# A host-transposed x, norms spread by GpSimd, and convolution taps that read PSUM in a hybrid decoder layer

### What is the reference?

```python
h = rmsnorm(x, g_pre_mix) * (1 + scale_m) + shift_m
proj = h @ w_in
xc, z, b_lg, a_lg, q_b, k_b, v_b = jnp.split(proj, [o1, o2, o3, o4, o5, o6], axis=-1)
xp = jnp.concatenate([jnp.zeros((b, CONV_WIDTH - 1, CONV_CH), dt), xc], axis=1)
xconv = jax.nn.silu(sum(xp[:, i:i + t] * conv_w[i] for i in range(CONV_WIDTH)))   # CONV_WIDTH = 4
qa, ka, va = jnp.split(xconv, 3, axis=-1)
...                                                    # l2norms, beta, decay
o_a, new_ssm = gated_delta_rule(qa, ka, va, beta, g, s0, chunk)
```

### What was edited?

The host also lays x out as blocks of [128 of the 1024 columns, column group, 256 rows]. The kernel loads it straight into `x_turned`, and the rows are loaded besides for the square sums alone. TensorE spreads the two columns of norms over 128 partitions (`rrms_rows`, in bank PB), ScalarE copies them to SBUF, GpSimd scales x by them in four parts (`xscale`), ScalarE modulates in place, and GpSimd splits. Bank PX goes; the chunks have three banks. ScalarE's copy of a chunk applies the first tap, VectorE's other three taps read the chunk from PSUM, and TensorE may sum chunk n once chunk n-3 has been convolved.

```diff
 def front_plan():
             put(n0 - 3 + tt, "xsquare", b, tt)
-            put(n0 - 2 + tt, "xscale", b, tt)
-            put(n0 + 2 * tt, "xturn", b, tt, 0)
-            put(n0 + 2 * tt + 1, "xturn", b, tt, 1)
+        put(n0 - 1, "rrms_rows", b)
+        for i in range(QX):                      # QX = 4
+            put(n0 + i, "xscale", b, i)
+            put(n0 + i + 1, "modulate", b, i)
...
-        xb = m.sb("chunk_read", [P, 2, BT])
-        yb = m.sb("chunk_convolved", [P, 2, OWN])
+        yb = m.sb("chunk_convolved", [P, PROJ, OWN])   # PROJ = 3
-        pp = m.ps("proj_ps", [P, 2, 512])
+        pp = m.ps("proj_ps", [P, PROJ, 512])
...
 sync:
                     if b > 1:
-                        sp.wait_ge(full["PX"], nth["PX"]["xturn", b - 1, tt, 1] + 1)
+                        sp.wait_ge(s_ss, NO * (b - 2) + tt + 1)
                     sp.dma_start(xt[:, tt], io["x"][t * P:(t + 1) * P, :]).then_inc(s_x[tt], 16)
+                def load_turned(b, i):
+                    sp.wait_ge(s_hl, 4 * (b - 1) + i + 1 if b > 1 else 4)
+                    sp.dma_start(xin[:, 2 * i:2 * i + 2, :], io["x_turned"][b, :, 2 * i:2 * i + 2, :]).then_inc(s_xi[i], 16)
 tensor:
-                    if n >= 2:
-                        pe.wait_ge(s_ev, n - 1)
+                    if n >= PROJ:
+                        pe.wait_ge(s_ev, n - PROJ + 1)
+                        pe.wait_ge(s_y, convs(n - PROJ + 1))
...
-                def xturn(b, tt, half):
-                    out = claim("PX", "xturn", b, tt, half)
-                    pe.wait_ge(s_xn, NO * (b - 1) + tt + 1)
-                    for c in range(4):
-                        last = tr(out[:, c * P:(c + 1) * P], xt[:, tt, (4 * half + c) * P:(4 * half + c + 1) * P], ident[:])
+                def rrms_rows(b):
+                    out = claim("PB", "rrms_rows", b)
+                    pe.wait_ge(s_rr, NO * b)
+                    for tt in range(NO):
+                        last = mm(out[:, BA + tt * P:BA + tt * P + P], rr[:, tt:tt + 1].broadcast_to([P, P]), ident[:], start=True, stop=True)
 scalar:
-                        ins = a.mul(xb[:, q, 0:width_of(b)], src[:, 0:width_of(b)], by)
+                        if kind == "conv":
+                            ins = a.activation(yb[:, q], src[:, 1:1 + OWN], ACT.Copy, scale=k["taps"][:, c:c + 1])
+                        else:
+                            ins = a.mul(yb[:, q], src[:, LEAD:LEAD + OWN], by)
...
-                def xscale(b, tt):
-                    a.activation(xt[:, tt], xt[:, tt], ACT.Copy, scale=rr[:, tt:tt + 1]).then_inc(s_xn, 1)
+                def rrms_rows(b):
+                    a.copy(rrb[:], src[:, BA:BA + OWN]).then_inc(read["PB"], 1)
+                def modulate(b, i):
+                    act.wait_ge(s_xn, QX * (b - 1) + i + 1)
+                    for kk in (2 * i, 2 * i + 1):
+                        last = shift_scale(kk, slice(0, OWN))
+                    last.then_inc(s_xm, 1)
 vector:
-                        for t in range(CW):
-                            src = xb[:, q, t + 1:t + 1 + OWN]
-                            if t == 0:
-                                ins = v.tensor_scalar(yb[:, q], src, tap, None, ALU.mult)
-                            else:
-                                ins = v.scalar_tensor_tensor(yb[:, q], src, tap, yb[:, q], ALU.mult, ALU.add)
+                        for t in range(1, CW):
+                            v.scalar_tensor_tensor(yb[:, q], pp[:, q, t + 1:t + 1 + OWN], k["taps"][:, t * CC + c:t * CC + c + 1], yb[:, q],
+                                                   ALU.mult, ALU.add).then_inc(s_tap if t < CW - 1 else s_y, 1)
 gpsimd:
+                def xscale(b, i):
+                    pool.wait_ge(read["PB"], nth["PB"]["rrms_rows", b] + 1)
+                    pool.wait_ge(s_xi[i], 16 * b)
+                    at = xin[:, 2 * i:2 * i + 2, :]
+                    g.tensor_tensor(at, at, rrb[:].unsqueeze(1).broadcast_to([P, 2, OWN]), ALU.mult).then_inc(s_xn, 1)
 host:
+        own["x_turned"] = np.ascontiguousarray(own["x_prompt"].reshape(NBLK, OWN, KD, P).transpose(0, 3, 2, 1))
```

More of the change, by code:

```diff
@@ L233, in evac @@
                     src = pt[:, i % 2].rearrange("p a (b t) -> p (a b) t", t=P)[:, :, 0:n]
-                    dst = k["xsT"][:] if t == 2 else k["xnT"][:, :, t * P:(t + 1) * P]
+                    dst = k["xsT"][:] if t == 2 else k["x_turned"][:, :, t * P:(t + 1) * P]
                     a.copy(dst, src).then_inc(s_ev, 1)
@@ L373 @@
 INVERT_BY_CHUNK = 7
+QX = 4
+PROJ = 3
 def front_plan():
@@ L420, in front_plan @@
     put(FIRST[LASTB] + SLOTS + HA + 3, "qsum", LASTB)
-    order = ("split", "mod_turn", "cumsum", "krows", "y16", "y32", "y64", "z64", "chain", "mt", "kfactors", "ba", "ba_turn", "z32", "xsquare", "xscale", "xturn", "spread", "wu",
+    order = ("split", "mod_turn", "cumsum", "krows", "y16", "y32", "y64", "z64", "chain", "mt", "kfactors", "ba", "ba_turn", "z32", "xsquare", "rrms_rows", "xscale", "modulate", "spread", "wu",
              "ksum", "gram", "mod", "z16", "turn")
@@ L442, in front @@
         whi, wlo = (m.sb(x, [P, SLOTS, KD, P], FR) for x in ("w_in_hi", "w_in_lo"))
-        hf = m.sb("h_slice", [P, 2, 4, P])
         hhi = m.sb("h_hi", [P, 2, KD, BT], FR)
@@ L454, in front @@
         sqs = m.sb("chunk_squares", [P, HA, OWN])
-        xb = m.sb("chunk_read", [P, 2, BT])
-        yb = m.sb("chunk_convolved", [P, 2, OWN])
+        yb = m.sb("chunk_convolved", [P, PROJ, OWN])
         tb = m.sb("chunk_tanh", [P, 2, OWN])
         xt = k["x_tiles"]
-        sq = m.sb("x_squares", [P, D], BF)
+        xin = k["x_turned"]
+        rrb = m.sb("x_rrms_rows", [P, OWN])
         ss, ms, rr = (m.sb(x, [P, NO]) for x in ("x_sumsq", "x_meansq", "x_rrms"))
@@ L478, in front @@
         kv, kvb, al, state = k["kv"], k["kvb"], k["al"], k["state"]
-        pp = m.ps("proj_ps", [P, 2, 512])
+        pp = m.ps("proj_ps", [P, PROJ, 512])
         BA = 512 - OWN - NS
-        BANKS = ("PX", "PB", "G0", "G1", "G2", "G3")
+        BANKS = ("PB", "G0", "G1", "G2", "G3")
         ps = {x: m.ps("front_ps_" + x, [P, 512]) for x in BANKS}
         plan = front_plan()
-        USES = {"xturn": ("PX",), "ba": ("PB",), "ba_turn": ("PB",), "mod": ("PB",), "mod_turn": ("PB",), "cumsum": ("PB",), "krows": ("PB",), "qrows": ("PB",), "ksum": ("PB",), "qsum": ("PB",), "spread": ("G0",), "gram": ("G2", "G3"),
+        USES = {"rrms_rows": ("PB",), "ba": ("PB",), "ba_turn": ("PB",), "mod": ("PB",), "mod_turn": ("PB",), "cumsum": ("PB",), "krows": ("PB",), "qrows": ("PB",), "ksum": ("PB",), "qsum": ("PB",), "spread": ("G0",), "gram": ("G2", "G3"),
                 "y16": ("G2",), "z16": ("G3",), "y32": ("G2",), "z32": ("G3",), "y64": ("G2",), "z64": ("G3",),
@@ L499, in front @@
         s_mm, s_ev, s_tap, s_y, s_th, s_so, s_sqr = (m.sem(x) for x in (
-            "chunk_summed", "chunk_evacuated", "tap_added", "chunk_conv_done", "chunk_tanh_done", "chunk_out_done", "chunk_squared"))
+            "chunk_summed", "chunk_read_by_act", "tap_added", "chunk_conv_done", "chunk_tanh_done", "chunk_out_done", "chunk_squared"))
         s_x = [m.sem(f"x_loaded_{p}") for p in range(NO)]
-        s_ss, s_ms, s_rr, s_xn = m.sem("x_sumsq_done"), m.sem("x_meansq_done"), m.sem("x_rrms_done"), m.sem("x_normed_done")
+        s_ss, s_ms, s_rr = m.sem("x_sumsq_done"), m.sem("x_meansq_done"), m.sem("x_rrms_done")
+        s_xi = [m.sem(f"x_turned_loaded_{i}") for i in range(QX)]
+        s_xn, s_xm = m.sem("x_normed_done"), m.sem("x_modulated")
         s_xf = m.sem("X_of_32_placed")
@@ L599, in _ @@
                     split(j)
+                for i in range(QX):
+                    load_turned(1, i)
                 sp.wait_ge(s_xz, 32)
@@ L605, in _ @@
                         mod(*args)
-                    elif task == "xturn" and args[2] == 1 and args[0] + 1 < NBLK:
+                    elif task == "xsquare" and args[0] + 1 < NBLK:
                         load_x(args[0] + 1, args[1])
+                    elif task == "modulate" and args[0] + 1 < NBLK:
+                        load_turned(args[0] + 1, args[1])
                     elif task == "blocks":
@@ L631, in chunk @@
                     b, j = CHUNKS[n]
-                    q, width, slot = n % 2, width_of(b), j % SLOTS
+                    q, width, slot = n % PROJ, width_of(b), j % SLOTS
                     pe.wait_ge(s_lo, j + 1)
-                    if n >= 2:
-                        pe.wait_ge(s_ev, n - 1)
+                    if n >= PROJ:
+                        pe.wait_ge(s_ev, n - PROJ + 1)
+                        pe.wait_ge(s_y, convs(n - PROJ + 1))
                     if n == FIRST[b]:
@@ L640, in chunk @@
                     for kk in range(KD):
-                        if n == FIRST[b] and kk % 4 == 0:
-                            pe.wait_ge(s_hl, 4 * b + 3 + kk // 4)
+                        if n == FIRST[b] and b == 0 and kk % 4 == 0:
+                            pe.wait_ge(s_hl, 3 + kk // 4)
```

(103 more changed lines are left out.)

### Where does the old version spend its time?

One profiled execution on the slowest core, in us unless ns is written; L12 is line 12 of the kernel. 1 busy time (PEld: TensorE's weight loads), 2 busy tenths in 40 slices (PEclk: granted clock), 3 DMA queues, 4 the chain that ended last, 5 costly groups with the idle time before them and its releaser, 6 DMA issues. The chain is left out here.

```text
span 909.6 us, 20781 instructions; the slowest of 8 cores (898.6 to 909.6 us)
## 1 busy us (share of the span) xinstructions
PE 801.3 (88%) x8334; PEld 726.4 (80%) x8334; DVE 539.3 (59%) x1462; ACT 443.2 (49%) x1063; POOL 89.2 (10%) x112
## 2 busy tenths in 40 slices
PE   3737888898999999999997989789797999999996
PEld 1437887898998988898886979566594999999994
DVE  2147666665766768577775742464456777754443
ACT  2077464653646556563653532265444566643331
POOL 3004131311113111210000000000000000000000
PEclk9568899989999999999997999889998999999998
DMA  8744323203132120202234310557674356555521
GB/s 251 217 119 121 98 74 65 74 8 86 48 68 71 17 53 25 45 2 43 52 83 99 94 19 2 153 163 208 166 212 140 117 182 181 187 193 168 179 93 48
DMA packets 142898, 96.08 MB, mean 106 GB/s; under 512 B 48493, under 2 KB 134810, under 8 KB 142802
## 3 DMA queue, kind: packets, MB, share of 16 engines
q1 hardware_dynamic: 142802, 94.74, 37.4%
HBM read 87.20 MB, written 7.39 MB: 104 GB/s over the span
## 5 line engine op out<-in xcount | busy, mean ns | idle before, releaser
L95 PE MATMUL proj_ps<-h_hi,w_in_hi 128*128 128x260 f32 (+1 forms) x640 | 194.3, 304 | 13.4 <-DVE h_lo L1284 12.1
L96 PE MATMUL proj_ps<-h_lo,w_in_hi 128*128 128x260 f32 (+1 forms) x640 | 185.7, 290 | 1.2 <-issue 1.2
L97 PE MATMUL proj_ps<-h_hi,w_in_lo 128*128 128x260 f32 (+1 forms) x640 | 184.7, 289 | 0.0
L95 PEld LDWEIGHTS proj_ps<-h_hi,w_in_hi 128*128 128x128 f32 x640 | 125.6, 196 | 16.7 <-issue 14.1
L96 PEld LDWEIGHTS proj_ps<-h_lo,w_in_hi 128*128 128x128 f32 x640 | 125.4, 196 | 1.9 <-issue 1.4
L97 PEld LDWEIGHTS proj_ps<-h_hi,w_in_lo 128*128 128x128 f32 x640 | 125.0, 195 | 0.0
L2562 DVE TENSOR_TENSOR w_lo<-w_raw,w_hi 128x1024 fp32r<-128x1024 f32 x64 | 78.4, 1226 | 54.7 <-ACT w_hi L2494 54.7
L1089 DVE SCALAR_TENSOR_TENSOR chunk_convolved<-chunk_read,taps,chunk_convolved 128x256 f32<-128x256 f32 x204 | 97.0, 475 | 3.4
L877 ACT ACTIVATE chunk_read<-proj_ps 128x260 f32<-128x260 f32 (+1 forms) x72 | 27.8, 386 | 130.6 <-PE proj_ps L97 130.4
L2494 ACT CAST w_hi<-w_raw 128x1024 fp32r<-128x1024 f32 x64 | 66.6, 1042 | 43.0 <-PE out_ps L97 43.0
L1086 DVE TENSOR_SCALAR chunk_convolved<-chunk_read,taps 128x256 f32<-128x256 f32 x68 | 23.8, 350 | 100.3 <-ACT chunk_read L877 87.2
(11 more groups left out here) (510 smaller groups left out, 1783.0 us busy)
## 6 DMA issues: line engine op xcount, KB each, us to landing
w_raw<-in_w_up SPq DMA_DIRECT2D x16, 1024.0 KB, 5.5
w_raw<-in_w_down SPq DMA_DIRECT2D x16, 1024.0 KB, 5.0
w_in_raw<-in_w_in SPq DMA_DIRECT2D x22, 512.0 KB, 5.0
p_w_ada_cols<-in_w_ada SPq DMA_DIRECT2D x4, 2048.0 KB, 17.2
w_ada_cols<-in_w_ada SPq DMA_DIRECT2D x8, 1024.0 KB, 6.6
oT<-in_x_prompt SPq DMA_DIRECT2D x14, 512.0 KB, 4.0
w_in_raw<-in_w_ada SPq DMA_DIRECT2D x8, 512.0 KB, 4.7
decayed_gram_scratch<-al SPq DMA_DIRECT2D x8, 512.0 KB, 4.2
```

Source lines behind the costliest of these rows:

```text
L95: nc.tensor.matmul(out, whi, mhi, start=first, stop=False)
L96: nc.tensor.matmul(out, whi, mlo, start=False, stop=False)
L97: return nc.tensor.matmul(out, wlo, mhi, start=False, stop=last)
```

### How long did it take before?

| what | value |
|---|---|
| median of 3 runs | 919.13 us (911.61 to 930.27) |
| the profiled execution | 911.39 us, span of its slowest core 909.6 us |
| cores' spans | 898.6 to 909.6 us |
| busy share, TensorE / VectorE / ScalarE / GpSimd | 88% / 59% / 49% / 10% |
| projection matmuls (L95, L96, L97), 640 each | 194.3, 185.7 and 184.7 us |
| first tap on VectorE (L1086), 68 | 23.8 us, 350 ns each |
| later taps on VectorE (L1089), 204 | 97.0 us, 475 ns each |
| copy of a chunk on ScalarE (L877), 72 | 27.8 us, 386 ns each |
| granted TensorE clock, mean by core | 0.934 to 0.953 |

### What was expected?

The prediction took TensorE to set the pace where the change acts. From 919 us it took 10 us of TensorE work and 5 us of hand-overs and added 1 us for loading x: 905 us, between 890 and 918.

### Faster or slower?

Change in run time: +4.9%.

The changed kernel takes 966.18 us (957.06 to 978.14) against 919.13 us (911.61 to 930.27): 1.0491 times the time before, 95% interval 1.0394 to 1.0589. The prediction was 905 us. The profiled execution took 961.21 us, its slowest core 959.5 us.

What follows compares the result with a forecast made beforehand.

Steps and rivals of the forecast that it cites:

- What bounds the front: Between 90 and 560 us TensorE sets the pace; its own largest waits, 10.4 and 9.1 us, are not touched.
- The step that failed: In the front, work taken off VectorE and ScalarE hardly saves time, as they wait for TensorE; 5 us allowed.
- The work taken off TensorE: 112 transposes in 28 sets of 0.43 us go, 12 us; less 1.5 us of products and 1 us waiting: 10 us.
- shorter hand-overs: Behind the waits of ScalarE and VectorE for TensorE, hand-overs get shorter: 5 us saved.
- took 1 us back: The second load of x, 1 MB a block, meets idle queues except at the start: 1 us lost.
- The products that spread the norms over the partitions: Added on TensorE: 14 products of the transposes' size, about 0.11 us each, 1.5 us in all.
- GpSimd's scaling: Four scalings of 1.3 us on GpSimd, 5.2 us in a block of about 50 us; needed four slots later.
- The strongest rival: Banks freed after VectorE's third tap: TensorE waits 0.5 us at 68 chunks, about 939 us; slower by over 2%: 0.11.

### Why was the prediction wrong?

**What bounds the front: right at the start, not for long.** It said that TensorE sets the pace, since the other engines wait for it and its own waits are short. That held for the kernel before. But its 10.4 us of waiting for the DMA of the inverse was a sign that the inverse came only just in time, and the prediction put it aside as not touched by the change.

**The step that failed: "The first tap (24 us of VectorE), the row scaling and the narrower modulation of ScalarE come off engines that wait for TensorE anyway".** The first tap carried more than its time. VectorE's loop hands out one step of the 16x16 inverse behind each tap and the rest behind the chunk; the count of taps that it subtracts stayed at four when three were left. So a chunk (128 columns of the projection) had six steps and not seven, a block's 33 steps needed a sixth chunk, and the inverse took 33.7 us where it had taken 27.4 us. TensorE then waited 2.1 to 5.3 us for the inverse's DMA in each of the eight blocks (31.7 us in all, 10.4 us before), and behind a wait of 5.3 us its granted clock stood at 0.50, so that a block took 59.4 us on average and not 55.0 us. This is the main cause of the outcome, shown both ways: with the count set to three, the changed kernel went from 1.0491 to 1.0059 times the time before (0.9969 to 1.0150), and the kernel before, with six steps to a chunk and nothing else, went to 1.0433 (1.0317 to 1.0548). The front, the stage with the projection, ended 39.6 us earlier in the first and 35.7 us later in the second.

The wait is not the whole price. Between the first and the last projection matmul TensorE was idle for 70.9 us in the changed kernel and for 46.4 us with the count set to three, as the mean of the eight cores, and the same matmuls kept it busy for 473.9 and 459.0 us: about 24 us of waiting and 15 us of slower work, at a mean granted clock by core of 0.92 to 0.93 where it was 0.95 to 0.97. The kernel before with six steps shows the same against itself with seven: 23 us and 14 us.

The Trainium skill's page "TensorE: Matmul & The Clock Gate" says in its Part 1 that the throttled clock is the default state and that activity releases it. The trace agrees: 1.00 up to a wait of 5.3 us, 0.50 behind it, and 1.00 again once TensorE had gone on working.

**The work taken off TensorE: right in kind, too high in size.** The prediction counted 10 us less on TensorE for the transposes (12 less 1.5 and 1, rounded up), 5 us of shorter hand-overs, which no row of the trace before stood behind, and took 1 us back. With the count set to three the front ends 6.7 us earlier than before, and the whole time cannot be told from that before. TensorE is busy there for 459.0 us where it was 465.2 us, and idle for 46.4 us where it was 44.8 us: some 6 us less work and nothing from hand-overs. The products that spread the norms over the partitions were counted as 14 of 0.11 us, 1.5 us in all, but the trace has 28 matmuls for them, four a block: 0.45 us from their start to that of the next operation, 3.2 us in seven blocks. Their waits came to 5.3 us where the transposes had 3.8 us.

The new layout of x by itself did not give even that. With the banks, ScalarE's copy and the four taps of before (and one tanh buffer), it was slower than before by 1.9% (1.0154 to 1.0230), its front ending 12 us later with TensorE idle for 57.3 us; the first tap on ScalarE, the taps from PSUM, the third bank and the second tanh buffer then brought the end 18.7 us forward (579.6 to 560.9 us). How that divides among them was not tried.

**GpSimd's scaling: its own time right, its effect on VectorE missed.** Four scalings of 1.3 us a block were forecast, and one took 1.37 us on average. What was left out is that VectorE stands still at times beside GpSimd. With the new layout of x alone, a 0.41 us product of tanh and convolved chunk took 1.49 us, until GpSimd's difference had ended, and the later taps, which there read the chunk from SBUF, went from 475 to 525 ns on average. Taps that read the chunk from PSUM were not held: 474 ns on average, 485 ns at most, in the changed kernel, where GpSimd scales just as much. The product of tanh and chunk still reads SBUF twice there: with the count set to three it took 515 ns on average, up to 1.48 us, where it had taken 418 ns.

The Trainium skill's page "SBUF — State Buffer", section "SBUF: two separate sides", calls the port pair that VectorE and GpSimd share an exclusive lock, held for a whole instruction, which VectorE needs for two inputs from SBUF or a two-port mode. The runs agree: the held product (1.49 us) has two inputs from SBUF, and a tap with its chunk in PSUM (485 ns at most) has one.

**The strongest rival: not met.** It feared that banks freed only after the third tap would hold TensorE up by 0.5 us a chunk, to 939 us. No wait of TensorE for a bank of the chunks stands in the trace of the changed kernel; three banks were enough. The time came out on that side for another reason.

**Left open.** What lowered the granted clock of two neighbouring cores behind the front, with TensorE fully busy (0.79 to 0.81 from 750 to 850 us), was not found; in the profiled execution of the changed kernel it made that part 24 us longer on the slowest core than it was before. The 15 us of slower work behind the waits were read from the traces, and no run changed the clock by itself.

### What carries over to other kernels?

An instruction in a hand-interleaved loop may pace something else: before one is taken out, look for what is handed out beside it, and count whether that still ends in the same slot. A wait of a few microseconds on the busiest engine for a result that comes just in time is a deadline, and a change off that engine can break it; the price is the wait plus the clock that falls behind it (here about 24 us of waiting and 15 us of slower work). Before work goes to GpSimd, look at which VectorE instructions read two operands from SBUF beside it; an operand that can stay in PSUM spares them the wait.

### What did the runs show of the hardware?

Some VectorE instructions beside a GpSimd instruction lasted until it had ended: a product of two operands in SBUF took 1.49 us in place of 0.41 us, and a 128x256 multiply by a scalar 1.34 us in place of 0.35 us. Taps with one operand in PSUM took at most 485 ns in the same company. Behind a wait of 5.3 us TensorE's granted clock stood at 0.50 (1.2 GHz) for a few microseconds after work resumed; there 64 small matmuls took 1.08 us where they take 0.74 us at full clock.
